# Dilated attention: group weights computed with tokens on partitions, and exponentials issued two steps ahead

**Profiler page.** How to read it: one execution, slowest core, us unless ns; L and a number is a source line. 1 busy time by engine, 2 the same in 40 slices (tenths; PEclk the granted TensorE clock), 3 DMA queues, 4 the chain that set the end, 5 groups by cost and what they waited for, 6 DMA issues and landing times. The chain is left out here.

```text
span 3211.7 us, 38864 instructions
## 1 busy us (share of the span) xinstructions
PE 2950.5 (92%) x16104; PEld 2468.1 (77%) x16104; DVE 1478.9 (46%) x1612; ACT 1103.5 (34%) x1500; POOL 81.8 (3%) x86
## 2 busy tenths in 40 slices
PE   6978999999999899999898868999999997789999
PEld 5968999998986578877676667788787785468877
DVE  5464323232513644444465645544446836643322
ACT  4443332222232223431353523333224336343321
POOL 0000000001300000000000000000002000000000
PEclk8979999999999999999999989999999998899999
DMA  3202332322221125556332111455555220023322
GB/s 113 73 14 66 92 91 76 90 88 95 79 79 54 40 76 160 155 147 176 109 88 70 53 40 40 136 153 158 147 152 113 79 81 14 14 79 93 99 80 81
DMA packets 409308, 292.57 MB, mean 91 GB/s; under 512 B 24723, under 2 KB 388180, under 8 KB 409186
## 3 DMA queue, kind: packets, MB, share of 16 engines
q1 hardware_dynamic: 407586, 287.28, 30.7%
q0 software_dynamic: 1600, 3.55, 0.7%
HBM read 286.12 MB, written 4.13 MB: 90 GB/s over the span
## 5 line engine op out<-in xcount | busy, mean ns | idle before, releaser
L197 DVE TENSOR_TENSOR w_lo<-w_raw,w_hi 128x2048 fp32r<-128x2048 f32 (+3 forms) x237 | 499.1, 2106 | 539.2 <-ACT w_hi L191 539.1
L191 ACT ACTIVATE w_hi<-w_raw 128x2048 fp32r<-128x2048 f32 (+3 forms) x237 | 416.0, 1755 | 277.6 <-PE ps L272 177.0
L270 PE MATMUL ps<-ffn_h_hi,w_hi 128*128 128x264 f32 (+1 forms) x1056 | 341.2, 323 | 6.5 <-DVE ffn_h_lo L380 6.5
L271 PE MATMUL ps<-ffn_h_lo,w_hi 128*128 128x264 f32 (+1 forms) x1056 | 340.2, 322 | 0.0
L272 PE MATMUL ps<-ffn_h_hi,w_lo 128*128 128x264 f32 (+1 forms) x1056 | 340.2, 322 | 0.0
L270 PE MATMUL ps<-up_act_hi,w_hi 128*128 128x512 f32 (+1 forms) x880 | 313.2, 356 | 18.1 <-PEq L655 18.1
L271 PE MATMUL ps<-up_act_lo,w_hi 128*128 128x512 f32 (+1 forms) x880 | 311.9, 354 | 0.0
L272 PE MATMUL ps<-up_act_hi,w_lo 128*128 128x512 f32 (+1 forms) x880 | 311.5, 354 | 0.0
L270 PE MATMUL ps<-up_h_hi,w_hi 128*128 128x512 f32 x704 | 279.8, 397 | 7.9 <-DVE up_h_lo L382 7.1
L271 PE MATMUL ps<-up_h_lo,w_hi 128*128 128x512 f32 x704 | 279.5, 397 | 0.0
L272 PE MATMUL ps<-up_h_hi,w_lo 128*128 128x512 f32 x704 | 279.5, 397 | 0.0
(11 more groups left out here) (536 smaller groups left out, 5499.5 us busy)
## 6 DMA issues: line engine op xcount, KB each, us to landing
mod_raw<-in_w_ada_dram SPq DMA_DIRECT2D x128, 384.0 KB, 4.3
w_raw<-in_ffn_w_gu_dram SPq DMA_DIRECT2D x88, 512.0 KB, 5.2
w_raw<-in_w_ffn_in_dram SPq DMA_DIRECT2D x88, 512.0 KB, 5.2
w_raw<-in_ret_w_in_dram SPq DMA_DIRECT2D x24, 1024.0 KB, 5.2
w_raw<-in_ffn_w_down_dram SPq DMA_DIRECT2D x32, 704.0 KB, 5.2
w_raw<-in_w_ffn_out_dram SPq DMA_DIRECT2D x32, 704.0 KB, 4.9
w_raw<-in_dsw_w_in_dram SPq DMA_DIRECT2D x18, 1024.0 KB, 5.1
w_raw<-in_gdn_w_in_dram SPq DMA_DIRECT2D x16, 1024.0 KB, 5.9
```

Source lines behind the costliest of these rows:

```text
L191: self.nc.scalar.activation(self.w_hi[:, s, 0:w.size], self.raw[:, s, 0:w.size], ACT.Copy).then_inc(self.hi_ready, 1)
L197: self.nc.vector.tensor_tensor(self.w_lo[:, s, 0:w.size], self.raw[:, s, 0:w.size], self.w_hi[:, s, 0:w.size].bitcast(F32), ALU.subtract). ...
L270: nc.tensor.matmul(out, w_hi, h_hi, start=first, stop=False)
L271: nc.tensor.matmul(out, w_hi, h_lo, start=False, stop=False)
```

**Old kernel.**

| | before |
|---|---|
| median of 3 runs | 3214.71 us (3213.34 to 3216.92) |
| profiled execution: its own time / its span | 3213.45 us / 3211.7 us |
| PE busy | 2950.5 us (92%) |
| DVE busy | 1478.9 us (46%) |
| ACT busy | 1103.5 us (34%) |
| granted TensorE clock, mean | 0.953 |
| attention stage, first score product to first product of the output projection | 2647.98 to 2785.53 us: 137.55 us |

**Computes.**

```python
DSW_GROUPS = ((128, 1), (512, 4), (2048, 16))    # 8 heads of 64

def dilated_window_group(q, k, v, bias_table, window, dilation):
    ...
    logits = jnp.einsum('brnqhd,brnkhd->brnhqk', qs, kb) + bias[None, None, None]
    logits = jnp.where(valid[None, None, :, None], logits, -jnp.inf)
    m = jnp.max(logits, axis=-1, keepdims=True)
    p = jnp.exp(logits - m)
    l = jnp.sum(p, axis=-1, keepdims=True)
    o = jnp.einsum('brnhqk,brnkhd->brnqhd', p / l, vb)
    lse = (m + jnp.log(l))[..., 0]
    ...

def dilated_attention_mixer(h, w_in, q_gain, k_gain, rel_bias, w_out):
    ...
    wts = jax.nn.softmax(jnp.stack(lses), axis=0)
    o = jnp.sum(wts[..., None] * jnp.stack(outs), axis=0)
    return o.reshape(Bsz, S, DSW_HG).astype(h.dtype) @ w_out
```

**Patch.** The weights of the groups are computed with tokens on partitions (128 x 4 blocks x groups x 4 heads). Group 0 already stands in token order. The maxima and sums of groups 1 and 2 are multiplied by a 0/1 mask ("mask") and brought to token order by four accumulated 0/1 products ("mix"). The weights are then copied out to 64 columns per head ("wide", on VectorE for the first quad, partly on ScalarE for the second), and a product with the identity turns each 128 x 128 block of them ("spread"). The rings of score buffers grow from two to three and those of the turned scores to two for every step, the exponentials of step n+2 stand behind the copy of step n, and scores may be issued one step earlier. Blank lines and some bookkeeping are left out.

```diff
@@ -850,10 +850,10 @@
             pick[bucket(away * step) if ok else REL_BUCKETS, m] = 1.0 if ok else MASKED
         picks.append(pick)
     c["dsw_pick"] = np.concatenate(picks, 1)
-    spread = np.zeros((P, 2, P), f)
-    for h in range(4):
-        spread[(h % 2) * 2 + h // 2, h // 2, (h % 2) * HD:(h % 2 + 1) * HD] = 1.0
-    c["dsw_spread"] = spread.reshape(P, -1)
+
+    perm = (i[:, None, None] % (P // QB) * QB + np.arange(QB)[None, :, None] == i[None, None, :]).astype(f)
+    c["dsw_perm"] = perm.reshape(P, -1)
+    c["dsw_blocks"] = (i[:, None] // (P // QB) == np.arange(QB)[None, :]).astype(f)
...
@@ -2926,8 +2926,10 @@
                 DilatedInputs(K, I, W, norm, qk, v, bias, sq, proj).run()
         y = [K.sb("dsw_y_" + n, [P, ATT_CH, SEQ], F32R, layer) for n in ("hi", "lo")]
-        K.sb("dsw_qk_kept", [P, 16, SEQ], ctx=layer)
-        heads = DilatedHeads(K, qk, v, bias, y, layer)
+
+        wide = K.sb("mix_wide", [P, 2, QB, 4 * HD], ctx=layer)
+        K.sb("dsw_qk_kept", [P, 12, SEQ], ctx=layer)
+        heads = DilatedHeads(K, qk, v, bias, y, wide, layer)
         stats = Squares(K, ONLY_X, heads.s[:].rearrange("p n u k -> p (n u k)"))
         add_projected(K, W["dsw_out"], y, ONLY_X, base=N_META, gate=gate, before=heads, stats=stats)
...
@@ -3166,30 +3168,32 @@
-    def __init__(self, K, qk, v, bias, y, ctx):
-        self.K, self.qk, self.v, self.bias, self.y = K, qk, v, bias, y
+
+    def __init__(self, K, qk, v, bias, y, wide, ctx):
+        self.K, self.qk, self.v, self.bias, self.y, self.wide_w = K, qk, v, bias, y, wide
         self.S = {n: K.sem("dilated_" + n) for n in
-                  ("loaded", "cleared", "scores", "taken", "max", "exp", "turned", "copied", "out", "kept", "shifted", "e",
-                   "weights", "mixed", "hi", "lo")}
+                  ("loaded", "scores", "taken", "max", "exp", "masked", "turned", "copied", "out", "kept", "shifted",
+                   "e", "w", "weights_0", "weights_1", "weights_2", "mixed", "hi", "lo")}
         self.outs = K.sb("dsw_outs", [P, 3, ATT_CH, SEQ], ctx=ctx)
-        self.s = K.sb("dsw_s", [P, 2, 4, 2 * P], ctx=ctx)
-        self.pt = K.sb("dsw_pt", [P, 2, 4, P], ctx=ctx)
+        self.s = K.sb("dsw_s", [P, 3, 4, 2 * P], ctx=ctx)
+        self.pt = K.sb("dsw_pt", [P, 4, 4, P], ctx=ctx)
         self.tops = K.sb("dsw_tops", [P, 2, 3, QB, 4], ctx=ctx)
         self.sums = K.sb("dsw_sums", [P, 2, 3, QB, 4], ctx=ctx)
-        self.minus = K.sb("dsw_minus", [P, 2, 4], ctx=ctx)
-        self.m_rows = K.sb("mix_m", [P, 3, SEQ], ctx=ctx)
-        self.m_row = self.m_rows[0:4, :, :]
-        self.l_row = K.sb("mix_l", [4, 3, SEQ], ctx=ctx)
-        self.t_row = K.sb("mix_t", [4, SEQ], ctx=ctx)
-        self.spread = K.sb("dsw_spread", [P, 2, P], ctx=ctx)
+        self.minus = K.sb("dsw_minus", [P, 3, 4], ctx=ctx)
+        self.perm = K.sb("dsw_perm", [P, QB, P], ctx=ctx)
+        self.blocks = K.sb("dsw_blocks", [P, QB], ctx=ctx)
+        self.masked = K.sb("dsw_masked", [P, QB, QB, 2, 2, 4], ctx=ctx)
+        self.natural = K.sb("dsw_natural", [P, QB, 2, 2, 4], ctx=ctx)
+        self.w = K.sb("mix_w", [P, QB, 3, 4], ctx=ctx)
+        self.l = K.sb("mix_l", [P, QB, 3, 4], ctx=ctx)
+        self.t = K.sb("mix_t", [P, QB, 4], ctx=ctx)
         self.steps = [(quad, g, b) for quad in range(2) for g in range(3) for b in range(QB)]
         per, n = 3 * QB, len(self.steps)
         after = {m: [] for m in range(n)}
+        after[per + 2].append(("mix", 0, 0))
         for g in range(3):
-            after[(g + 1) * QB + 1].append(("rows", 0, g))
-            after[per + 7 + g].append(("spread", 0, g))
-        for g in range(3):
-            after[per + 9 + g].append(("rows", 1, g))
+            after[per + 5 + g].append(("spread", 0, g))
+        after[n - 1].append(("mix", 1, 0))
         for g in range(3):
             after[n - 1].append(("spread", 1, g))
...
@@ -3215,16 +3219,16 @@
     def row_ready(self, pe, row):
         if row == 0:
-            pe.wait_ge(self.S["taken"], self.items.index(("rows", 3 * QB + 11, (1, 2))) + 1)
+            pe.wait_ge(self.S["taken"], self.items.index(("mix", 6 * QB - 1, (1, 0))) + 1)
         if row % 2 == 0:
             pe.wait_ge(self.S["lo"], row // 2 + 1)
     def gpsimd(self, pool):
-        self.K.nc.gpsimd.memset(self.m_rows[:], 0.0).then_inc(self.S["cleared"], 1)
+        pass
     def sync(self, sp):
-        sp.dma_start(self.spread[:].rearrange("h c w -> h (c w)"), self.K.const["dsw_spread"][:])\
-            .then_inc(self.S["loaded"], 16)
+        load_all(self.K, sp, [(self.perm[:].rearrange("p r w -> p (r w)"), self.K.const["dsw_perm"][:]),
+                              (self.blocks[:], self.K.const["dsw_blocks"][:])], self.S["loaded"])
     def tensor(self, pe):
...
@@ -3245,22 +3249,23 @@
                         mm = nc.tensor.matmul(self.half(t)[:, u % 2, at:at + P], query,
                                               tile(qk[half, dilated_place(g, quad, u // 2, 1), :], kb),
                                               start=True, stop=True)
-            elif kind == "rows":
-                quad, g = what
-                pe.wait_ge(S["exp"], self.last(quad, g) + 1)
-                for k, src in enumerate((self.tops, self.sums)):
-                    for b in range(QB):
-                        mm = nc.tensor.transpose(self.half(t)[0:4, k, b * P:(b + 1) * P], src[:, quad, g, b, :],
-                                                 K.ident[:])
+            elif kind == "mix":
+                pe.wait_ge(S["loaded"], 32)
+                pe.wait_ge(S["masked"], what[0] + 1)
+                for r in range(QB):
+                    mm = nc.tensor.matmul(self.half(t)[:, 0, 0:QB * 16], self.perm[:, r, :],
+                                          self.masked[:, r].rearrange("p b g k u -> p (b g k u)"),
+                                          start=r == 0, stop=r == QB - 1)
             else:
                 quad, g = what
-                pe.wait_ge(S["loaded"], 16)
-                pe.wait_ge(S["weights"], quad + 1)
+                pe.wait_ge(S["weights_%d" % g], quad + 1)
                 if quad and g < 2:
                     pe.wait_ge(S["kept" if g else "copied"], n_steps)
                 for c in range(2):
-                    mm = nc.tensor.matmul(self.half(t)[:, c, :], self.spread[:, c, :], self.m_rows[:, g, :],
-                                          start=True, stop=True)
+                    for b in range(QB):
+                        mm = nc.tensor.matmul(self.half(t)[:, c, b * P:(b + 1) * P],
+                                              self.wide_w[:, g % 2, b, c * P:(c + 1) * P],
+                                              K.ident[:], start=True, stop=True)
             mm.then_inc(S["scores"], 1)
...
@@ -3271,7 +3276,7 @@
             for u in range(4):
                 for m in range(len(self.tiles(n))):
                     mm = nc.tensor.transpose(K.ps[:, 4 + self.turned_bank(n) + m, u * P:(u + 1) * P],
-                                             self.s[:, n % 2, (u % 2) * 2 + u // 2, m * P:(m + 1) * P], K.ident[:])
+                                             self.s[:, n % 3, (u % 2) * 2 + u // 2, m * P:(m + 1) * P], K.ident[:])
             mm.then_inc(S["turned"], 1)
         def values(n):
@@ -3285,16 +3290,16 @@
                 h = 4 * quad + u
                 for m, kb in enumerate(tiles):
                     mm = nc.tensor.matmul(out, self.v[g][:, kb, h * HD:(h + 1) * HD],
-                                          self.pt[:, self.turned_bank(n) + m, u, :], start=m == 0,
+                                          self.pt[:, n % 2 * 2 + m, u, :], start=m == 0,
                                           stop=m == len(tiles) - 1)
             mm.then_inc(S["out"], 1)
         def may_issue(t, n):
             kind, m, what = self.items[t]
             taken = max([item[1] for item in self.items[:max(t - 1, 0)]], default=0)
-            if kind == "rows" and self.last(*what) > n or kind == "spread" and what[0]:
+            if kind == "mix" and m > n + 3 * (1 - what[0]) or kind == "spread" and what[0]:
                 return False
-            return m <= n + 2 and taken <= n + 1
+            return m <= n + 3 and taken <= n + 2
         issued = 0
         for n in range(n_steps + 1):
...
@@ -3316,20 +3321,18 @@
             nk = P * len(self.tiles(n))
             act.wait_ge(S["max"], n + 1)
             for u in range(4):
-                ins = nc.scalar.activation(self.s[:, n % 2, u, 0:nk], self.s[:, n % 2, u, 0:nk], ACT.Exp,
-                                           bias=self.minus[:, n % 2, u:u + 1],
-                                           accum_out=self.sums[:, quad, g, b, u:u + 1])
+                ins = nc.scalar.activation(self.s[:, n % 3, u, 0:nk], self.s[:, n % 3, u, 0:nk], ACT.Exp,
+                                           bias=self.minus[:, n % 3, head[u]:head[u] + 1],
```

(135 more changed lines are left out.)

**Outcome.** The kernel now needs 1.4% less time.

The changed kernel takes 3169.4 us (median of 4 runs, 3167.55 to 3169.99) against 3214.03 us before. The ratio is 0.9861, 95% interval 0.9845 to 0.9876: 44.6 us faster.

What follows compares the result with a forecast made beforehand. A chain of waits between engines, with no engine full, was taken to set the loop's pace. 27 (loop) + 9 (end) - 3 (given back) = 33 us; 3214.7 - 33 = 3181.7, rounded to 3183 us, range 3173 to 3197.

Steps and rivals of the forecast that it cites:

- crowding of the second quad: Attention loop: the second quad's extra VectorE masks, wide copies, sums and spread products crowd some steps; 13.5 us above the floor.
- The chain of exponentials, copy and turning: Attention loop: exponentials two steps ahead remove most of ScalarE's 36.7 us of waits; 86 us instead of 113, 27 less.
- floor: Attention loop: its lower limit, ScalarE's 68.5 us of work plus some 4 us to fill the pipeline.
- The end: Last transposes of maxima to first spread: small operations on 128 partitions cut 17.2 us to about 8, 9 us less.
- The spreads and the 3 us given back: Spreads up to the projection stay near 7 us; weights loaded in smaller pieces and hand-offs cost 3 us.
- The way to slower: Loop bounded by TensorE at low clock, nothing won there; added work costs 14 us against 9: 3220 us; slower 0.02.

**Why the prediction missed its range: the new weights were credited with nothing in the loop.**

The forecast was 33 us less: 27 in the loop of the 24 steps, from exponentials two steps ahead, 9 at the end, 3 given back (3183 us, after rounding, is 31.7 us less). The stage lost 46.9 us in the trace and the kernel 44.6 us in time.

- **The main cause.** The two halves of the change brought nearly all of it each by itself, and the new weights brought more than the new depth. With the weights computed with tokens on partitions and the order of the steps as before, the kernel took 3188.6 us, 24.4 us less; in the trace it is 13.7 us in the loop and 12.4 us behind it. With exponentials two steps ahead and deeper buffers and the old weights it took 3195.3 us, 18.6 us less; in the trace it is 17.6 us in the loop and nothing behind it. Only 3.2 us of the loop's 34.5 us (113.2 to 78.6 us) needed both. The forecast had it the other way round, 27 us for the depth and 6 for the weights.
- **The step that failed: the weights' work inside the loop was priced at zero or as a cost.** The sum counted the new weights at the end, and in the loop only as crowding of the second quad. There they saved 13.7 us. 10.6 us of this lie in three one-tile steps of the second quad, which took 5.3, 7.0 and 6.9 us and then 2.9 us each. Two of them had been stretched by spreads of the first quad, part of that at a low clock (the last of these spreads took 3.33 us before, and 1.98 us where it stood earlier). With these spreads standing two steps earlier and that quad's weights not normalised, the kernel before took 3203.1 us against 3211.6, its loop was 10.1 us shorter, and the three steps took 2.9, 3.4 and 4.4 us. The third had been stretched by the transposes of maxima and sums to rows, which share TensorE's order with the scores: with those of two of the three groups not issued it took 2.9 us, and the kernel 3207.6 us, while with three quarters of all of them left out it still took 6.8 us. So that piece cost by its place and not by its length. The two gains overlap in that third step, so they do not add up.
- **The chain of exponentials, copy and turning: the mechanism was right, the size was not.** The forecast took the loop to 86 us by the depth, with the new weights only in its way. The depth alone took it to 95.5 us, so the 27 us were 17.6. ScalarE still waited 17.5 us for the turning, and 9.1 us for maxima while VectorE worked on the rows of the first quad's weights.
- **Place and amount.** With the old order of the steps, leaving out the 8.2 us of normalisation of the first quad's weights changed nothing (3210.8 against 3212.6 us, ratio 0.9987 to 1.0006), nor did leaving out three quarters of the transposes to rows (3211.0 us). That holds for that work in that order. With exponentials two steps ahead the trace has ScalarE waiting 5.83 us at a stretch for maxima behind the same normalisation. In the old order the maxima and the subtraction on the rows, which no run left out, stand in a step of 8.95 us that the new weights took to 7.07 us; that they cost these 1.9 us is read from the trace and was not tested. Cheap weights also are ready in time for the earlier place of the spreads; whether the old weights, ready only at 2722.6 us, could have used it was not tried.
- **Crowding.** The forecast put 13.5 us on top of a floor of 72.5 us (68.5 us of work for ScalarE and 4 us to fill the pipeline). ScalarE is busy for 64.7 us of the new loop, waits 2.4 us while it fills and 11.8 us for the turning, 9.9 us of these behind the three spreads. The allowance was near, the floor 5.4 us too high. The spreads are the largest wait that is left in the loop.
- **The end.** From the last products that move maxima and sums to the first spread 17.2 us were to become 8; they became 6.65 us. The small operations cost 0.17 to 0.25 us as forecast. The copy to 64 columns that the first spread waits for was VectorE's, 0.69 us, while ScalarE's of 1.05 us, the price in the forecast, ran beside it.
- **The spreads and the 3 us given back.** From the second quad's first spread to the output projection it took 7.2 us before (the forecast's 7.7 us are the busy time of the spreads, which reaches past the projection's first product) and 5.4 us after, and nothing was given back. Together these two terms were 4.8 us on the wrong side. The 1.8 us go with the clock and not with the smaller pieces: it was 0.67 before and 1.00 after, and with one set of turned scores the same new spreads took 6.95 us at a clock of 0.76. That part is luck.
- **The way to slower did not come.** TensorE did not bound the steps at a low clock. The granted clock of the loop rose from 0.84 to 0.97, and TensorE's busy time in it fell from 82.6 to 68.6 us for nearly the same number of instructions (632 and 636).

**What to carry to other kernels.**

In a loop where several engines hand work around, a block of side work costs by where it stands and by whom it holds up at that moment, and not by its length alone. In the old order of the steps 8 us of VectorE arithmetic cost nothing, and moving three spreads of 2 us each two steps earlier was worth 10 us. Such a price holds only for the order that it was measured in: with exponentials two steps ahead the same arithmetic held ScalarE up for 5.8 us, and spreads, which had cost nothing in two-tile steps of 5 to 6 us, stood in steps of 5.4 to 7.7 us where such steps without them took some 3.

When a diff makes side work cheaper, look for pieces that also changed their place, and price the new place from the idle time of the steps there. Where two parts of a change touch one loop, credit each with the waits that it removes and name those that the other part must remove: here the deeper order alone ran into VectorE's rows. When two runs each remove something, compare them step by step before adding their gains.

**What the runs showed of the hardware.**

VectorE's time went by the elements of one partition and not by the partitions: the steps of the weights took 1.75 us on 4 x 1536 elements and 0.17 to 0.21 us on 128 x 16 to 128 x 48, and 0.68 us on 4 x 512; an operation of the same kind on 128 x 512 took 0.69 us. The Trainium skill, "VectorE: DVE Perf Modes", in the section on the TRN2 errata, gives (N + 151) / 0.96 ns for an fp32 `tensor_tensor` of N elements; by it 1536, 512 and 16 elements take 1757, 691 and 174 ns, and the traces agree (1746 to 1747, 679 and 174 to 176 ns in the mean).

The reciprocal is far dearer per element than the other operations: 3.34 us for 512 elements of a partition and 0.25 us for 16, that is about 6.2 ns for each more element, where the product went up by 1.04 ns ((1746 - 679) ns over 1024 elements). Laying 2048 values over 128 partitions instead of 4 took it from the longest operation of the end to an ordinary small one.

A plain fp32 product with the identity on 128 x 128 shows as two instructions, and eight of them took 2.05 us at a full clock, where eight transposes of the same shape took 1.04 to 1.09 us. The Trainium skill, "Perfetto Trace Analysis", in the section on transposes under TensorE's performance, advises the transpose operation over a standard matmul for such turning; these rows agree, and no run here used it for the spreads.
